# A new static order for five engines in a fused projection and differential attention stage: finer TensorE pieces, later tanh, earlier gates

## The diff under test

`plan()` alone gives other orders; the instructions are the same but for one thing: a unit's 8 matmuls are emitted as four parts of two where they were two parts of four (no matmul more), and a pv piece has up to 4 key tiles where it had up to 8. The budget of other TensorE work between two steps' scores is computed by another formula (with 0.5 us more when the oldest waiting piece is more than 6 us late). Units of the next head become due from 9 us after the head's start where it was 14. ScalarE's square goes 0.6 us later in the plan, its tanh 2.3 us later, VectorE's silu 1.7 us later, and GpSimd's gate 2.5 us earlier (9.5 us after the unit pair where it was 12.0).

```diff
--- before.py
+++ after.py
@@ -141,19 +141,19 @@
 
     def after(t, what):
         kind, k = what[0], what[1]
-        if kind == "unit" and what[2] == 1:
+        if kind == "unit" and what[2] == 3:
             put("dve", t + 0.2, "evict", k)
             if k % 32 == 31 and 32 < k < 32 * HEADS - 1:
                 put("pool", t + 0.5, "wq", k // 32 + 1)
             if k % 2:
                 b = k // 2
-                put("act", t + 2.2, "square", b)
-                put("act", t + 2.3, "tanh", b)
+                put("act", t + 2.8, "square", b)
+                put("act", t + 4.6, "tanh", b)
                 put("pool", t + 2.2, "values", b)
-                put("dve", t + 5.0, "sums", b)
-                put("dve", t + 5.1, "silu", b)
-                put("pool", t + 6.6, "norm", b)
-                put("pool", t + 12.0, "gate", b)
+                put("dve", t + 5.4, "sums", b)
+                put("dve", t + 6.8, "silu", b)
+                put("pool", t + 6.8, "norm", b)
+                put("pool", t + 9.5, "gate", b)
                 put("sp", t + 12.0, "qk", b)
         elif kind == "pv" and what[5]:
             g = k
@@ -165,15 +165,15 @@
             put("pool", t + 11.8, "store", g)
 
 
-    parts, free = [None], {"unit": -1e3, "pv": -1e3}
+    parts, sums, free = [None], [None], {"unit": -1e3, "pv": -1e3}
 
     def ready(t, item):
         due, _, _, what = item
         if due > t:
             return False
         if what[0] == "pv":
-            return what[3] > 0 or what[2] > 0 or free["pv"] <= t
-        return parts[0] == what[1] if what[2] else parts[0] is None and free["unit"] <= t
+            return sums[0] == what[1:4] if what[2] or what[3] else sums[0] is None and free["pv"] <= t
+        return parts[0] == what[1:] if what[2] else parts[0] is None and free["unit"] <= t
 
     def fill(t, budget):
         while budget > 0:
@@ -186,28 +186,30 @@
             t += cost
             budget -= cost
             if what[0] == "pv":
+                g, row, nb = what[1], what[2], tile_of(half_rows(what[1])[what[2]]) + 1
+                sums[0] = (g, row, what[4]) if what[4] < nb else (g, 1, 0) if row == 0 else None
                 if what[5]:
                     free["pv"] = t + 1.5
-            elif what[2]:
+            elif what[2] == 3:
                 parts[0] = None
                 free["unit"] = t + 2.0
             else:
-                parts[0] = what[1]
+                parts[0] = (what[1], what[2] + 1)
             after(t, what)
         return t
 
     for k in range(32):
-        for a in (0, 1):
-            put("pe", -160 + 4 * k + a * 0.9, "unit", k, a)
-        after(-160 + 4 * k + 1.8, ("unit", k, 1))
+        for a in range(4):
+            put("pe", -160 + 4 * k + a * 0.45, "unit", k, a)
+        after(-160 + 4 * k + 1.8, ("unit", k, 3))
     put("pool", -20, "wq", 1)
     t = 0.0
     for h in range(HEADS):
         if h + 1 < HEADS:
             put("pool", t + 12, "bias", h + 1)
             for i in range(32):
-                for a in (0, 1):
-                    push(t + 14 + 4.4 * i + 0.9 * a, 0.89, "unit", 32 * (h + 1) + i, a)
+                for a in range(4):
+                    push(t + 9 + 4.4 * i + 0.01 * a, 0.45, "unit", 32 * (h + 1) + i, a)
         for n, (i, s, b0, b1) in enumerate(HSTEPS):
             p, r = divmod(i, 4)
             g = 16 * h + 2 * p + r // 2
@@ -218,7 +220,7 @@
             put("pe", t - 0.9, "scores", h, n)
             put("act", t, "exp", h, n, 0)
             put("act", t + e, "exp", h, n, 1)
-            fill(t - 0.3, 1.7 * (2 * e) / 2.47 - (0.4 if last else 0.0))
+            fill(t - 0.2, 2 * e - 0.33 * -(-(b1 - b0) // 4) - (0.4 if last else 0.0) + (0.5 if pend and pend[0][0] < t - 6 else 0.0))
             t += 2 * e
             if not last or r % 2 == 0:
                 continue
@@ -233,8 +235,8 @@
                         put("sp", td + 0.3, "turn", g, row, q // 2)
             for row, ii in enumerate(half_rows(g)):
                 nb = tile_of(ii) + 1
-                for j in range(0, nb, 8):
-                    push(t + 11 + 0.001 * j + 0.1 * row, 0.07 * min(8, nb - j), "pv", g, row, j, min(nb, j + 8), row == 1 and j + 8 >= nb)
+                for j in range(0, nb, 4):
+                    push(t + 11 + 0.001 * j + 0.1 * row, 0.08 * min(4, nb - j), "pv", g, row, j, min(nb, j + 4), row == 1 and j + 4 >= nb)
     while pend:
         t = fill(t, 99) + 0.1
     return {e: [x[2] for x in sorted(todo[e])] for e in todo}
@@ -464,9 +466,9 @@
                         pe.wait_ge(s_evict, k)
                     elif 6 <= k < 32:
                         pe.wait_ge(s_evict, k - 5)
-                for kk in range(4 * part, 4 * part + 4):
+                for kk in range(2 * part, 2 * part + 2):
                     m = pe.matmul(ps[:, bank, :], xT[:, kk, tb * 128:(tb + 1) * 128], wq[:, :, kk, :], start=(kk == 0), stop=(kk == 7))
-                if part:
+                if part == 3:
                     m.then_inc(s_unit, 1)
             elif kind == "scores":
                 scores(pe, *what[1:])
```

## The program it belongs to

```python
h = rms_norm(x, norm_gain)
z = h @ w_in                                  # 1024 -> 6144
# group A: causal conv of width 4, RG-LRU scan, gated by silu (before the attention stage)
q, k = rms_norm(zq), rms_norm(zk)             # 8 heads, 2 components of 64
s1 = q1 @ k1.T * scale + bias ; s2 = q2 @ k2.T * scale + bias      # causal
p  = softmax(s1) - lam * softmax(s2)
att = rms_norm(p @ v) * gain * (1 - lam_init) # v has 128 columns
y_att = att * silu(g_att)
x = x + concat(y_lru, y_att) @ w_out
```

## Where the time went without the edit

| | |
|---|---|
| time, median of 3 runs | 2867.48 us (2859.25 to 2923.42) |
| the profiled execution's own time | 2850.48 us |
| its span | 2848.9 us |
| busy share PE / DVE / ACT / POOL | 69% / 61% / 59% / 37% |
| 800 to 2350 us, busy of 1550: PE / DVE / ACT / POOL | 1115.05 / 1076.47 / 1066.95 / 888.18 us |
| granted TensorE clock, all 8 cores | 0.864 to 0.871 |

### Profiler output for the unedited kernel

The page is one execution under the profiler, slowest core; times in us unless marked ns, Lnnn a source line. Parts: engine busy times, 40 slices in busy tenths (PEclk is TensorE's granted clock), DMA queues, the critical chain, the costliest instruction groups (busy, mean ns, idle before and its releaser), DMA issues.

```text
span 2848.9 us, 45222 instructions; the slowest of 8 cores (2823.9 to 2848.9 us)
## 1 busy us (share of the span) xinstructions
PE 1958.6 (69%) x12560; PEld 946.0 (33%) x12610; DVE 1743.9 (61%) x3589; ACT 1666.8 (59%) x3317; POOL 1051.3 (37%) x1729
## 2 busy tenths in 40 slices
PE   3477777746377676677767767767767766654998
PEld 2423233312133333333333333333333333331443
DVE  4657878853377667667767767767766775550111
ACT  2367878841467677677667666666767767750000
POOL 0000000018456556645745646646565661110000
PEclk8799999979689799889989978979989987667999
DMA  4421122021445645645655464565564554549666
GB/s 141 137 37 26 27 29 31 19 34 22 54 86 98 99 82 102 107 85 98 102 95 93 92 106 86 95 96 91 96 107 87 101 94 89 98 84 170 199 213 185
DMA packets 746628, 263.09 MB, mean 92 GB/s; under 512 B 714723, under 2 KB 725388, under 8 KB 746380
## 3 DMA queue, kind: packets, MB, share of 16 engines
q1 hardware_dynamic: 685004, 216.66, 38.4%
q0 software_dynamic: 56768, 26.75, 7.6%
q10 hardware_dynamic: 4608, 16.78, 1.4%
HBM read 79.19 MB, written 34.62 MB: 40 GB/s over the span
## 4 chain that ended last, share of the span: by engine, by line
PE 28%; DVE 22%; issue 16%; POOL 13%; ACT 7%; SPq 6%; DMA 6%; DVEq 1%; POOLq 0%; ACTq 0%
PE ps L468 7%; ACT E L610 6%; PE ps L515 6%; PE ps L531 5%; PE ps L486 4%; POOL rs L874 4%; DVE E L780 4%; SPq L979 3%; DVE E L783 3%; POOL qn L882 2%; PE ps L509 2%; POOL st L884 2%; DVE zs L751 2%; SPq L954 2%; PE ps L437 2%
## 5 line engine op out<-in xcount | busy, mean ns | idle before, releaser
L610 ACT ACTIVATE E<-ps 128x896 bf16<-128x896 f32 (+6 forms) x1280 | 1103.8, 870 | 361.5 <-PE ps L515 359.1
L515 PE MATMUL ps<-K,Q 64*128 64x512 bf16 (+3 forms) x2480 | 392.7, 395 | 370.3 <-ACT E L610 290.2
L468 PE MATMUL ps<-wq,xT 128*128 128x512 bf16 x2048 | 534.6, 405 | 94.3 <-DVE zs L751 61.5
L783 DVE TENSOR_TENSOR E<-E,E 128x896 bf16<-128x896 bf16 (+5 forms) x640 | 417.2, 652 | 67.7 <-DVE E L780 1.4
L531 PE MATMUL ps<-V,PT 128*128 128x128 bf16 x4224 | 344.3, 245 | 22.3 <-DMA PT<-E 22.3
L531 PEld LDWEIGHTS ps<-V,PT 128*128 128x128 bf16 x4224 | 293.7, 112 | 143.7 <-issue 136.9
L780 DVE TENSOR_SCALAR E<-E,rho 128x896 bf16<-128x896 bf16 (+5 forms) x640 | 318.4, 497 | 6.2
L468 PEld LDWEIGHTS ps<-wq,xT 128*128 128x128 bf16 x2048 | 189.7, 103 | 385.7 <-issue 232.1
L751 DVE COPY zs<-ps 128x512 f32<-128x512 f32 x256 | 175.9, 687 | 217.6 <-PE ps L468 143.3
L515 PEld LDWEIGHTS ps<-K,Q 64*128 64x128 bf16 x2480 | 81.2, 96 | 565.4 <-issue 555.9
L486 PE MATMUL ps<-wo,mixc 128*128 128x512 bf16 x1003 | 224.2, 383 | 63.9 <-DMA mixc<-yscr 62.9
(11 more groups left out here) (94 smaller groups left out, 2375.7 us busy)
## 6 DMA issues: line engine op xcount, KB each, us to landing
xa<-x SPq DMA_DIRECT2D x8, 2048.0 KB, 10.5
xres<-x SPq DMA_DIRECT2D x32, 512.0 KB, 5.7
out<-ores ACTq DMA_DIRECT2D x32, 512.0 KB, 5.8
mixscr<-ylb SPq DMA_DIRECT2D x32, 256.0 KB, 2.8
wq<-w_in POOLq DMA_DIRECT2D x32, 256.0 KB, 8.8
yscr<-yb POOLq DMA_DIRECT2D x128, 64.0 KB, 2.6
mixc<-mixscr SPq DMA_DIRECT2D x8, 1024.0 KB, 8.7
PT<-E SPq DMA_TRANSPOSE x384, 4.0
```

The costliest lines, as they stand in the source:

```text
L468: m = pe.matmul(ps[:, bank, :], xT[:, kk, tb * 128:(tb + 1) * 128], wq[:, :, kk, :], start=(kk == 0), stop=(kk == 7))
L515: m = pe.matmul(ps[:, 2 * slots[comp] + seg, 0:(hi - lo) * 128], Q[d, qs * 128:(qs + 1) * 128], K[h % 2][d, lo * 128:hi * 128], start=(hi ...
L610: act.activation(out=(E2[g % 2] if comp else E1[g % 3])[:, at + b0 * 128:at + b1 * 128], in_=ps[:, 2 * slot:2 * slot + 2, :].rearrange("p ...
L783: v.tensor_tensor(out=E1[g % 3][:, x], in0=E1[g % 3][:, x], in1=E2[g % 2][:, x], op=ALU.add).then_inc(s_mixp, 1)
```

## Expected

The prediction took fixed lists waiting for each other, with no engine full, to bound the sweep with projections. It summed 2867 - 85 (gate wait) - 15 (evening out) = 2767 us, range 2695 to 2850.

## Measured

The kernel now needs 5.3% less time.

The changed kernel takes 2716.85 us (median of 4 runs, 2703.81 to 2756.68) against 2863.36 us before: ratio 0.9467, 95% interval 0.9413 to 0.9521, so 146 us less. The profiled execution took 2721.86 us against 2850.48 us. In some executions of most kernels the cores of one die show a lower granted clock and the time is longer (2756.68 us here): ratios and intervals leave these out, medians do not.

What follows compares the result with a forecast made beforehand.

Steps and rivals of the forecast that it cites:

- The wait for the gate: Attention sweep with projections: ScalarE's tanh waits 154 us in all for GpSimd's gate; nearly all goes, perhaps 15 us stays.
- The share of it that shortens the kernel: Sweep with projections: of some 140 us of tanh waiting removed, 0.6 counts as gain, 85 us; part returns as score waits.
- TensorE's new list: Sweep with projections: finer pieces remove no work but even out pv work and late pieces, 15 us of 525 us mutual waits.
- The last head and the other stages keep their time: Outside the sweep with projections: the last head's 210 us, without units, and the stages around it stay unchanged.
- The way to the other side: Sweep: extra filling and moved pv pieces delay scores; ScalarE's score wait grows by half, 140 us, giving about 2885 us.

## Review

### Why the prediction was right in its direction and main term, and short in its sum

The main cause of the 146 us is that each engine works through a fixed list, and in the old lists ScalarE came to the tanh of a pair of units (two row tiles of the next head's projections) before GpSimd had come to the gate of the pair before, which reads the same buffer; all exponentials stood behind that tanh. At 63 of 111 pairs GpSimd's own list favoured this: the gate stood behind the copy into V of the next pair, which waits for the same evictions as that tanh. These pairs held 94 us of the waiting on one core; with the new places there are none. With only the places of the six items behind a pair of units changed, and TensorE's list that of before, the kernel took 2763.14 us, 100 us of the 146, and on one core the wait for the gate fell from 150.7 to 46.2 us. With those places old and TensorE's list new it took 2820.73 us, 43 us less than before, and the wait was 180.3 us. The second cause is that the next head's units are due 5 us sooner: added to the new places alone this took 34 us (2763.14 to 2729.58 us), TensorE's wait for transposes into K, the keys of the next head, went from 63.4 us to none, and ScalarE's idle time around the borders between heads fell by 27 us, as much as the mean core gained.

**The wait for the gate, "154 us, perhaps 15 to stay".** The forecast read its cause from the plan's times, the tanh at 11.1 us and the gate at 12.0 us. That is right as far as it goes; it did not see the copy into V that stood ahead of the gate. More than 15 us stayed, 34.8 us in 39 pieces, as the real sweep doesn't keep to the plan's times; but these pieces are at most 2.1 us long, where they had been up to 6.0.

**The share of it that shortens the kernel, "0.6 of some 140 us, 85 us".** The new places gave 100 us, near the 85. But this is no proof of the factor: with a second buffer under the tanh, which takes the wait away and changes no list, the kernel took 2806.72 us, 57 us less, about 0.37 of the 150.7 us of waiting that went. ScalarE, let through, stood at the next things, 60 us more for scores and 36 us more for evictions. The new places also put the square 0.6 us later and sums, silu and norm behind it; with them the wait for evictions was 30.0 us and not 78.4, and ScalarE's waits in all were 47 us less than with the second buffer. So the term came out near in part by luck, for two reasons of which one was given. Which of the other places carries these 47 us wasn't tried.

**TensorE's new list, "15 us", by evening out.** This step failed. It gave 43 us by itself (the interval of the ratio, 0.9655 to 0.996, allows 10 to 99 us; the mean core of the profiled execution gained 42), and hardly through finer pieces: with units in two parts and pv pieces of up to 8 tiles as before, and all else changed, the kernel took 2716.99 us, the changed one 2716.85. The forecast had named the units' earlier due time in no term, and had no term for the borders between heads, where TensorE waited 40.5 us in 7 pieces for K on one core. That wait depends on how soon the last unit of a head is projected, normed and transposed. It also grows when the sweep gets faster (63.4 us with the new places, 83.8 with the second buffer), so it would have eaten part of the main gain had the units not come earlier. With the units from 14 us again, and all else changed, the kernel took 2745.13 us, 28 us more; part of that is the tanh's wait, which rose from 34.2 to 82.2 us.

**The last head and the other stages keep their time.** Nearly so. The last head's exponentials took 195 us before and 187 after, and 195 with the units and pv pieces as coarse as before, so some 8 us came here, from the finer pieces (means of eight cores; the slowest core's time doesn't show them). The time ahead of the first exponential (739 and 733 us) and behind the last (307 and 312 us) hardly moved.

**The way to the other side, more waiting for scores.** It didn't come. ScalarE's wait for scores went from 319.9 to 276.1 us; with the new places alone it rose, but by 15 us only. The price named for it, 2885 us, does not follow from the forecast's own terms: 140 us on top of 2767 is 2907. The waits that grew are those of the pv pieces, which multiply the mixed probabilities by V, for their transposes (17.8 to 55.6 us), of the units' matmuls for evictions (36.1 to 69.0 us) and of the squares for evictions (42.4 to 59.9 us). They hold a part of what was freed.

The Trainium skill, in "Perfetto Trace Analysis", section "Optimization Strategy", advises to look at the gaps of the engine of interest and find the semaphore, and the instruction behind it, that ends them. That reading found the tanh's gaps here. The same page, in "Identifying the Most-Contended Engine", says to optimize the engine with the highest occupancy first, and to judge TensorE by other measures than its matmul busy time. Of the other three, VectorE came first in this sweep (69.4% busy) with ScalarE next (68.8%) and GpSimd last (57.3%), and the gaps that paid were ScalarE's.

Not settled: what the new formula for TensorE's other work between two steps' scores is worth (13 us across two sets of runs, within their scatter), which of the five other places helps beside the tanh against the gate, and whether the gate moved ahead of the copy into V would do without the later tanh.

### What to carry to other kernels

Where engines run fixed lists, compare for every shared buffer the place of the writer on its list with the place of the reader that frees it: a writer placed earlier can stall all work behind it though no engine is full. Look also at what stands ahead of that reader on its own list, and whether it waits for the same thing as the writer. Take a fraction of such a wait as the gain (here 57 us of 151 when only the wait went), look for where the freed engine stands next, and for waits at the borders of the outer loop, which can grow as its inside gets faster (40.5 to 63.4 and 83.8 us here). Sum the waits of an engine whose work doesn't change: on one core of eight kernels here that sum followed the span within 5 us.

### What the runs showed of the hardware

TensorE's granted clock was higher with the fuller stream of matmuls, with no matmul changed: 0.88 in the sweep before (busy 1115 of 1550 us), 0.92 after (1079 of 1420 us), while in the last head, where it is busy 123 of 210 us, it was 0.72, and at a border between heads in the kernel before, 1425 to 1432 us, where it was busy 1.10 of 7 us, it was at the lower of its two levels:

```profile
1350.00:1425.00 75.00, 53.80 (x419) 25.41 (x419) 55.42 (x128) 50.05 (x114) 53.21 (x86) 0.91 0.64 106
1425.00:1432.00 7.00, 1.10 (x6) 0.16 (x4) 3.96 (x13) 2.71 (x5) 2.98 (x6) 0.50 0.73 131
```

A score group of four 512-column matmuls took 1.04 us behind that pause. From 1144 to 1154 us, where the granted clock was the higher of the two levels, it took half of that:

```profile
1144.00:1154.00 10.00, 8.62 (x72) 4.41 (x72) 8.91 (x23) 8.71 (x21) 4.72 (x10) 1.00 0.47 93
1144.94 0.50 PE L515 MATMUL ps<-K,Q 64*128 64x512 bf16 x4 [1.25 <-ACT E L610]
```

So the pause cost TensorE more than its own length. By the Trainium skill, "TensorE: Matmul & The Clock Gate", section "What's actually happening", the throttled clock is the default state and activity releases it; the rows agree in direction. What part of the 146 us this gave back was not taken apart.
